# Forgetting heads one step deeper in the heads' pipeline, and row turns moved

**Trace summary.** How to read it: one execution, slowest core, us unless ns; L and a number is a source line. 1 busy time by engine, 2 the same in 40 slices (tenths; PEclk the granted TensorE clock), 3 DMA queues, 4 the chain that set the end, 5 groups by cost and what they waited for, 6 DMA issues and landing times.

```text
span 1706.5 us, 20959 instructions
## 1 busy us (share of the span) xinstructions
PE 1661.8 (97%) x7926; PEld 1376.1 (81%) x7926; DVE 1309.2 (77%) x1346; ACT 1089.9 (64%) x1039; POOL 123.5 (7%) x181
## 2 busy tenths in 40 slices
PE   9999999999999999999999999999999999999996
PEld 7777787888787787788888888888788888888885
DVE  6667555544656665798898898988888988988986
ACT  5557545344436655677777777777677777777774
POOL 0000000000000000011111111111011111111110
PEclk9999999999999999999999999999999999999998
DMA  9731525555553242399999899999899999999993
GB/s 321 258 111 60 201 78 179 191 192 176 195 196 124 74 173 94 121 350 382 370 348 381 325 362 373 370 350 376 304 361 373 356 367 359 342 365 384 351 373 130
DMA packets 150993, 460.64 MB, mean 270 GB/s; under 512 B 10545, under 2 KB 13297, under 8 KB 150897
## 3 DMA queue, kind: packets, MB, share of 16 engines
q1 hardware_dynamic: 104864, 283.63, 46.2%
q0 software_dynamic: 45328, 174.60, 27.9%
q10 hardware_dynamic: 704, 1.08, 0.2%
HBM read 458.24 MB, written 1.05 MB: 269 GB/s over the span
## 4 chain that ended last, share of the span: by engine, by line
PE 90%; DVE 5%; ACT 2%; issue 2%; DMA 0%; DVEq 0%; ACTq 0%
PE ps L1390 27%; PE ps L1392 27%; PE ps L1391 27%; DVE w_lo L785 2%; PE ps L1812 1%; PE ps L1420 1%; ACT w_hi L454 1%; PE ps L1673 1%; PE ps L1651 1%; PE ps L1559 1%; PE ps L1763 1%; PE ps L1764 0%; PE ps L1774 0%; PE ps L1773 0%; PE ps L1572 0%
## 5 line engine op out<-in xcount | busy, mean ns | idle before, releaser
L785 DVE TENSOR_TENSOR w_lo<-raw,w_hi 128x2048 fp32r<-128x2048 f32 x431 | 982.4, 2290 | 217.4 <-ACT w_hi L454 215.9
L454 ACT ACTIVATE w_hi<-raw 128x2048 fp32r<-128x2048 f32 x431 | 826.9, 1920 | 395.4 <-PE ps L1392 386.9
L1390 PE MATMUL ps<-w_hi,x_hi 128*128 128x512 f32 (+1 forms) x1152 | 449.3, 390 | 1.0 <-DVE x_lo L803 0.7
L1392 PE MATMUL ps<-w_hi,x_lo 128*128 128x512 f32 (+1 forms) x1152 | 445.4, 387 | 0.0
L1391 PE MATMUL ps<-w_lo,x_hi 128*128 128x512 f32 (+1 forms) x1152 | 445.2, 386 | 0.0
L1390 PE MATMUL ps<-w_hi,xe_hi 128*128 128x512 f32 x896 | 353.8, 395 | 5.9 <-DVE w_lo L785 3.2
L1392 PE MATMUL ps<-w_hi,xe_lo 128*128 128x512 f32 x896 | 349.5, 390 | 0.0
L1391 PE MATMUL ps<-w_lo,xe_hi 128*128 128x512 f32 x896 | 349.4, 390 | 0.0
L1390 PEld LDWEIGHTS ps<-w_hi,x_hi 128*128 128x128 f32 x1152 | 216.6, 188 | 47.2 <-issue 3.8
L1392 PEld LDWEIGHTS ps<-w_hi,x_lo 128*128 128x128 f32 x1152 | 216.5, 188 | 44.4
L1391 PEld LDWEIGHTS ps<-w_lo,x_hi 128*128 128x128 f32 x1152 | 216.6, 188 | 42.3
(11 more groups left out here) (254 smaller groups left out, 1049.4 us busy)
## 6 DMA issues: line engine op xcount, KB each, us to landing
raw<-w_e SPq DMA_DIRECT2D x171, 1024.0 KB, 7.4
raw<-w_e POOLq DMA_DIRECT2D x165, 1024.0 KB, 7.7
raw<-w_ff SPq DMA_DIRECT2D x33, 1024.0 KB, 5.0
raw<-w_in SPq DMA_DIRECT2D x22, 1024.0 KB, 5.3
raw<-w_mkv SPq DMA_DIRECT2D x16, 1024.0 KB, 5.1
raw<-w_out SPq DMA_DIRECT2D x8, 1024.0 KB, 5.0
raw<-w_mq SPq DMA_DIRECT2D x8, 1024.0 KB, 5.0
raw<-w_mo SPq DMA_DIRECT2D x8, 1024.0 KB, 5.8
```

The source lines that it names most:

```text
L454: act.activation(w_hi[:, n % SPLIT, :], raw[:, n % RAW, :], ACT.Copy).then_inc(hi_split, 1)
L785: dve.tensor_tensor(w_lo[:, n % SPLIT, :], raw[:, n % RAW, :], w_hi[:, n % SPLIT, :].bitcast(F32), ALU.subtract).then_inc(lo_split, 1)
L1390: pe.matmul(o, xh, wh, start=first, stop=False, **kw)
L1392: return pe.matmul(o, xl, wh, start=False, stop=last, **kw)
```

**Old kernel.**

- time, median of 3 runs: 1703.28 us
- the profiled execution: its own time: 1708.29 us
- its span in the profile: 1706.5 us
- PE busy: 1661.8 us (97%)
- DVE busy: 1309.2 us (77%)
- ACT busy: 1089.9 us (64%)
- the chain that ended last: PE 90%, DVE 5%, ACT 2%, issue 2%
- mean granted TensorE clock: 0.993 of full speed
- PE passes of the units, lines 1390 to 1392: 81% of the chain

**Task.**

```python
def block(args):                       # hybrid_mixer, one block of 128 queries
    qb1, qb2, qbf, cb, start = args
    causal = key_idx[None, :] <= (start + jnp.arange(Q_BLOCK))[:, None]
    ...
    o_d = jnp.einsum('bhqk,bkhe->bqhe', (p1 - lam * p2).astype(v_d.dtype), v_d)      # 4 differential heads
    sf = (jnp.einsum('bqhd,bkhd->bhqk', qbf, k_f).astype(jnp.float32) * ATTN_SCALE
          + jnp.transpose(cb, (0, 2, 1))[..., None] - c_k)
    pf = jax.nn.softmax(jnp.where(causal, sf, -jnp.inf), axis=-1)
    o_f = jnp.einsum('bhqk,bkhd->bqhd', pf.astype(v_f.dtype), v_f)                   # 8 forgetting heads
...
mixed = jnp.concatenate([o_d.reshape(B, S, D_DIFF_OUT), o_f.reshape(B, S, D_FOX)], axis=-1)
return mixed @ w_out

def memory_cross_attention(h, mem_n, w_q, w_kv, w_o):
    ...
    p = jax.nn.softmax(s, axis=-1).astype(v.dtype)
    o = jnp.einsum('bhqm,bmhd->bqhd', p, v).reshape(B, S, D_MODEL)
    return o @ w_o
```

**Patch.** Two functions tell each engine which item is transposed and which is weighed with the values in a step. Differential heads keep their places (transposed one step after their scores, weighed two steps after). Forgetting heads are transposed two steps after and weighed three steps after; the loop has one step more, 15 on PE, and step 5 transposes nothing. PE turns groups 0 to 2 of `mixed` ahead of the last `pv`, and group 3 inside the first unit of the output projection, behind its first two tiles; DVE writes the first two tiles of `x_lo` ahead of its work on the last item. In the memory's steps PE turns group 0 in step 4, group 1 in step 5, group 2 behind the last step and group 3 inside the next unit. The four groups of these two turns now use banks 4, 5, 6 and 7.

```diff
--- before.py
+++ after.py
@@ -80,6 +80,18 @@
 def item_maps(i):
 
     return [2 * i, 2 * i + 1] if i < N_DIFF else [N_DIFF + i]
+
+
+def turned_at(s):
+
+    i = s - 1 if s <= N_DIFF else s - 2
+    return i if 0 <= i < ITEMS and (i < N_DIFF) == (s <= N_DIFF) else None
+
+
+def weighted_at(s):
+
+    i = s - 2 if s < N_DIFF + 2 else s - 3
+    return i if 0 <= i < ITEMS and (i < N_DIFF) == (s < N_DIFF + 2) else None
 
 
 def map_item(m):
@@ -196,7 +208,9 @@
 
             if tn == 6:
                 return (6, 4, 7, 5)[g]
-            return (6, 7, 4, 5)[g] if tn % 6 in (1, 2, 4) else 6 + g % 2
+            if tn % 6 in (2, 4):
+                return 4 + g
+            return (6, 7, 4, 5)[g] if tn % 6 == 1 else 6 + g % 2
 
         def ck_rows(f):
 
@@ -568,15 +582,15 @@
                 splits(n0 + 16, n0 + 17)
                 for g in range(4, 8):
                     keep_qk(g)
-                for s in range(ITEMS + 1):
+                for s in range(ITEMS + 2):
                     if s in (1, 3, 9):
                         evict(7 + (1, 3, 9).index(s))
                     if s in SPLIT_STEPS:
                         split(n0 + 17 + SPLIT_STEPS.index(s))
                     if s < ITEMS:
                         exps(s)
-                    if s >= 1 and s not in KV_STEPS:
-                        keep_pt(s - 1)
+                    if turned_at(s) is not None and s not in KV_STEPS:
+                        keep_pt(turned_at(s))
                     if 3 <= s < 3 + N_DIFF:
 
                         i = s - 3
@@ -589,8 +603,8 @@
                         link(ins)
                         act.activation(sub[:, 2, :], sub[:, 0, :], ACT.Sqrt, scale=1.0 / P, bias=eps_c[:, 1:2]).then_inc(sub_est, 1)
                         link(act.activation(spare[:, :], eps_c[:, 0:1], ACT.Exp))
-                    if s >= 1 and s in KV_STEPS:
-                        keep_pt(s - 1)
+                    if turned_at(s) is not None and s in KV_STEPS:
+                        keep_pt(turned_at(s))
                 turn_hi(6 * l + 2, lambda k: 64)
                 splits(n0 + 21, n0 + 23)
                 half_turns(6 * l + 3, lambda k: 16 + 8 * l + k, n0 + U_OUT, 1)
@@ -1040,7 +1054,10 @@
 
                 for f in range(CK_FIRST):
                     make_decay(f)
-                for s in range(ITEMS + 2):
+                def turn_mixed(tiles):
+                    turn_lo(6 * l + 2, lambda k: 64, tiles)
+
+                for s in range(ITEMS + 3):
                     if 1 <= s <= N_DIFF:
                         weigh(s - 1)
                     if s < ITEMS:
@@ -1051,13 +1068,16 @@
                     if s == 0:
                         for f in range(CK_FIRST, N_FOX):
                             make_decay(f)
-                    if N_DIFF < s <= ITEMS:
-                        weigh(s - 1)
                     if s == N_DIFF + 3:
                         norm_heads()
-                    if s >= 2:
-                        take_pv(s - 2)
-                turn_lo(6 * l + 2, lambda k: 64)
+                    i = weighted_at(s)
+                    if i is not None:
+                        if i == ITEMS - 1:
+                            turn_mixed(range(2))
+                        if i >= N_DIFF:
+                            weigh(i)
+                        take_pv(i)
+                turn_mixed(range(2, KT))
                 splits(n0 + 21, n0 + 23)
 
                 def add_chunk(c, unit):
@@ -1108,7 +1128,9 @@
                                                     ps[:, 2 + i % 2, tt * SEQ:(tt + 1) * SEQ], einv[:, i, tt:tt + 1],
                                                     None, ALU.mult)
                         ins.then_inc(source_ready if i == MEM_HEADS - 1 else mpv_taken, 1)
-                turn_lo(6 * l + 4, lambda k: 64)
+                    if s == MEM_HEADS:
+                        turn_lo(6 * l + 4, lambda k: 64, range(2))
+                turn_lo(6 * l + 4, lambda k: 64, range(2, KT))
                 splits(n0 + 30, n0 + 31)
                 half_turns(6 * l + 5, lambda k: 48 + 8 * l + k, n0 + U_MO, 1 - l, l == 1)
                 if l:
@@ -1599,14 +1621,16 @@
                     if s == 0:
                         for f in range(CK_FIRST, N_FOX):
                             turn_ck(f)
-                    if 1 <= s <= ITEMS:
-                        turn_p(s - 1)
-                    if s >= 2:
-                        pv(s - 2)
+                    if turned_at(s) is not None:
+                        turn_p(turned_at(s))
+                    if s == ITEMS + 2:
+                        turn(6 * l + 2, (0, 1, 2))
+                    if weighted_at(s) is not None:
+                        pv(weighted_at(s))
 
                 def half_turns(tn, b, after=True):
 
-                    unit(b, 0, 0, tn=tn - 1)
+                    unit(b, 0, 0, tn=tn - 1, between=lambda: turn(tn - 1, (3,)))
                     unit(b + 1, 1, 0, tn=tn - 1)
                     unit(b + 2, 0, 1)
                     turn(tn, (0, 1))
@@ -1624,7 +1648,6 @@
                     else:
                         keep_warm(14, 0)
 
-                turn(6 * l + 2)
                 pe.wait_ge(acc_free, a0 + 10)
                 half_turns(6 * l + 3, n0 + U_OUT)
 
@@ -1662,6 +1685,8 @@
                                 c = (2 * tt + b) * P
                                 ins = pe.transpose(ps[:, 6 + i % 2, c:c + P], mem_p(i)[:, tt, b * P:(b + 1) * P], ident[:, :])
                         ins.then_inc(mp_turned, 1)
+                    if s >= MEM_HEADS:
+                        turn(6 * l + 4, (s - MEM_HEADS,))
                     if s >= 2:
                         i = s - 2
                         pe.wait_ge(mp_kept, MEM_HEADS * l + i + 1)
@@ -1673,7 +1698,7 @@
                                 ins = pe.matmul(ps[:, 2 + i % 2, tt * SEQ:(tt + 1) * SEQ], mem_pt(i)[:, c:c + P],
                                                 kv[:, b, D + i * MEM_HD:D + (i + 1) * MEM_HD], start=b == 0, stop=b == 1)
                         ins.then_inc(mpv_done, 1)
-                turn(6 * l + 4)
+                turn(6 * l + 4, (2,))
                 half_turns(6 * l + 5, n0 + U_MO, after=l == 0)
                 if l == 0:
                     f0 = n0 + U_FFN
```

**After the run.** New time over old: 1.0055, so slower.

The changed kernel took 1714.3 us (median of 4 runs, 1713.75 to 1717.6), the kernel before 1703.87 us (4 runs, 1702.71 to 1705.51). The ratio is 1.0055, with a 95% interval of 1.0043 to 1.0067: slower by 0.55%, some 9.4 us (the two medians lie 10.4 us apart).

The account below looks back on a forecast made before the run. The prediction took PE to bound the kernel, busy for 97% of the span. Savings of 4.6 us in the heads, 0.5 in the memory's steps and 0.6 of clock sum to 5.7: 1703.3 to 1697.6 us, range 1693.5 to 1702.0.

Parts of the forecast that it names:

- PE is the bound, and only its idle time can be saved: Whole kernel: PE is busy for 97% of the span; time is saved only where it idles, and moved work saves nothing.
- PE idles 3.4 us in the heads' last steps of layer 0: Forgetting heads' last steps with the turn of mixed: 94 PE instructions need 10.2 of 13.6 us, leaving about 3.4 idle.
- The exponentials get a step more, and some 2 us of that idling go per layer: Forgetting heads' last steps: the change takes some 2 of 3.4 us idle; with 0.3 earlier, 2.3 a layer, 4.6 in all.
- The 0.3 us ahead of the last value unit: Steps before the last value unit: of about 2.0 us of PE idling per layer, the change takes some 0.3.
- The wait for the last differential head's weighing stays: Before the last value unit: transposition's 2.0 us wait on a differential head's weighing stays, limiting the gain there to 0.3.
- Three groups of the turn hide behind the last copy: End of the heads' last steps: three groups of transpositions go under the last copy, within the 2 us saved per layer.
- Less idling keeps the clock up in layer 1, 0.6 us won: Layer 1's heads' last steps: 2.6 us are lost to a granted clock of 0.81; a quarter, 0.6 us, is won back.
- The memory's steps gain 0.25 us a layer: Turn to the unit's first pass: 1.98 us, of which 1.74 is moved work; 0.25 a layer remain, 0.5 in all.
- The rival: Forgetting heads: DVE or ACT sets the pace, lower clock in layer 0 costs 2.6 us; near 1706 us, slower chance 0.05.

**Why the prediction was wrong.**

The prediction was 1697.6 us (1693.5 to 1702.0), faster. The kernel took 1714.3 us against 1703.9. The main cause is ScalarE's (ACT's) order of work, which the change left as it was in two places where PE's order moved: altering it in both took the kernel from 1714.3 to 1699.8 us.

**The late copy, the larger part.** With the copy of the transposed probabilities put ahead of the exponentials of its step, and nothing else altered in the changed kernel, the ratio to before fell from 1.0055 to 1.0008, some 8 us. With the late copy PE idled in front of 7 products with the values, 6.2 us in all; with the early copy 2 such waits of 1.9 us were left. The granted clock averaged 0.9915 over the runs with the late copy, 0.9941 with the early copy and 0.9945 before. In the profile of the changed kernel it was at 1.2 GHz for 10 us of the heads' last steps in layer 0.

**The late split.** The change has PE turn the last quarter (group 3) of the heads' output inside the first unit of the output projection. ACT waits for that turn before it splits the next unit's weights, and PE then waits for their low part, w_lo. With that unit split ahead of group 3's rows, and nothing else altered in the changed kernel, the ratio fell to 1.0026, some 5 us. Two waits of 2.3 us for w_lo, one in each layer, were gone.

With both orders altered the kernel took 1699.8 us, ratio 0.9972. So the change with the right orders is worth about 4.8 us, the two orders cost about 14.1, and 9.4 us of loss is what is left. The single edits sum to 13.0 us, so they are nearly independent. The gain comes from the heads: with the deeper heads and the early copy alone, and no turn moved, the kernel took 1700.6 us, ratio 0.9974.

Step by step:

- *PE is the bound, and only its idle time can be saved.* Right as far as it goes: what was added is PE's idle time, and its lower clock, which is no idle time.
- *PE idles 3.4 us in the heads' last steps of layer 0.* Too high. It priced every instruction like a transposition, at 0.109 us; the trace has PE busy for 11.3 of 13.6 us, which leaves 2.3.
- *The exponentials get a step more, and some 2 us of that idling go per layer, 2.3 us with the steps ahead of the last value unit.* This step failed. PE transposed a head one step later, but ACT's copy still came behind the exponentials of two heads later. The wait moved from the transposition (5.1 us) to the product (6.2 us). The forecast looked at what PE waits for, and did not write down what ACT does ahead of it. With the early copy the wait was 1.9 us, and with the deeper heads and the early copy alone PE came to the output projection of layer 0 1.45 us sooner (159.43 against 160.88 us), so even then the 2.3 was too high. The 0.3 us ahead of the last value unit did not come: that stretch got 0.8 us shorter, but it holds 10 instructions fewer, 1.1 us of work at the forecast's own price. In the step that now transposes nothing, PE waits 0.93 us for the last differential head's copy.
- *The wait for the last differential head's weighing stays.* Right: 2.0 us before and after.
- *Three groups of the turn hide behind the last copy.* The fourth was put at nothing without a reason. Turning it inside the next unit makes ACT wait for PE in the middle of that unit, with the next split behind: 3.0 us of idling on ACT in layer 0, and 2.3 us on PE in each layer.
- *Less idling keeps the clock up in layer 1, 0.6 us won.* Wrong in sign. The clock average fell by 0.0030, by estimate about 5 us. In layer 0's profile it went to 1.2 GHz at about 153 us. From 149.0 to 152.0 us PE had been busy for only 1.58 us, with a single wait of 1.42 us for the copy. The kernel with only the deeper heads lost 0.0063 of clock, and the early copy gave all of it back (0.9959). The Trainium skill, page "TensorE: Matmul & The Clock Gate", section "A second HAM failure mode: psum-queue depth-cycling", describes a kernel in which frequent short idles between groups of matmuls were enough to make the clock swing between its two levels. The trace agrees in part: no wait of PE in the heads' last steps was longer than 1.42 us, but ahead of this fall stands one such wait and not many.
- *The memory's steps gain 0.25 us a layer.* Right in kind, off in size: 0.5 us in the traces.
- *The rival: ACT or DVE paces the heads, the lower clock reaches layer 0, 1706 us.* The nearest to what happened, given too little chance (0.05 for slower by over 0.2%) and too small a price: it counted 2.6 us of clock once and no late split. Its mechanism is half right. ACT had time to spare (busy for 10.6 of the 17.5 us in the heads' last steps of layer 0); its order held PE up, and not its load.

What stays open: why the deeper heads alone lost more clock (0.9882, in 4 runs) than the whole change (0.9915, in 4 runs). That the late copy lowers the mean clock is shown by taking it away; that the clock falls at the late copies is not. The stretches at 1.2 GHz lie at other steps in different profiles of nearly the same PE program. In the one with the deeper heads alone, layer 0's fall comes at about 139 us, behind a wait of 0.93 us that the kernels with the early copy have as well. So a profile shows where the clock fell in that execution, not where it always falls. And no run puts the copy first in the kernel before, so it is not shown how much of the 4.8 us needs the deeper heads at all.

**What to carry to other kernels.**

When a stage of one engine is moved to a later step, move the stages of the other engines that feed and follow it in their own orders too: a copy that stands behind a later item's work gives the won step back. A wait that one engine makes on another's mid-unit work also holds up everything behind it in its order, here the next weights. Judge such a change by the sum of PE's waits and by the mean granted clock over several runs, since in a kernel bound by PE idles can be paid twice, as here.

**What the runs showed of the hardware.**

- A lower clock without a long idle: with only the deeper heads and waits of PE of at most 1.3 us at the products, 6.7 us in all over both layers, the mean granted clock was 0.9882 and the kernel took 1715.1 us. With the copy put first and 1.9 us of such waits left it was 0.9959 and 1700.6 us, 14 us less. The idle time is 4.8 us of that; the clock, by estimate 13 us, overlaps with it, since the two sum to more than the 14.
- The granted clock differs from run to run of one kernel: 0.992 to 0.996 over 44 runs of before, whose times went from 1702.0 to 1709.6 us.
